# A four-slot weight ring whose split slabs are written over themselves and held until TensorE has read them

## The chip, the core and the metric

The kernel runs on one core of a Trainium2 chip. The metric is the device time of one execution in microseconds (us). Five engines each work through an instruction list of their own: TensorE (PE; its weight loads are listed apart as PEld), VectorE (DVE), ScalarE (ACT), GpSimd (POOL) and SyncE (SP, which here does little but issue DMAs). They meet only through semaphores.

## The reference, cut to what matters

The program is two transformer-like blocks, one after the other, on a single sequence of 256 tokens (272 with 16 meta tokens in the first block). What the change touches is the part of it that multiplies activations with large weight matrices at nearly full fp32 precision:

```
# first block, per layer l of 2
h = h + _rms_norm(merged @ w_out[l], norm_mix_post[l])
f = _conv_ffn(_rms_norm(h, ...), ffn_w_up[l], ffn_conv_w[l], ffn_conv_b[l], ffn_w_down[l])
h = h + _rms_norm(f, norm_ffn_post[l])
# second block, per layer i of 2: two gated feed-forwards around a mixer
x = x + 0.5 * gate * swiglu(h, ffn_w_gate[i, 0], ffn_w_up[i, 0], ffn_w_down[i, 0])
...
def swiglu(h, w_gate, w_up, w_down):
    return (jax.nn.silu(h @ w_gate) * (h @ w_up)) @ w_down
```

`D_MODEL` is 1024 and `D_FF` is 2816.

## The kernel before, in words

**Slabs.** All weights come through one stream of 596 slabs, built by `stream()` (line 85): a slab is 128 output columns of a weight matrix, 128 partitions by 1024 fp32 values (512 KB), or by 1408 (704 KB, `SLOT`) for half a column block of a down projection. The five programs at the end of `build` walk the same list in the same order. Slab n lives in slot n % 4 (`RING` = 4).

**Two kinds of slab.** 204 slabs (attention and mixer projections) are used as they are: TensorE reads `ring` directly (`project`, L292, or L300 and L481). The other 392 are *split*: ScalarE writes a rounded copy into `ring_hi` (`halves`, L659), then the low half, slab minus rounded copy, goes into `ring_lo`, by VectorE for slots 0 to 2 (L1074) and by GpSimd for slot 3 (L1530). TensorE then makes three matmuls per 128 columns, `ring_hi` by the high activations (L311), `ring_hi` by the low ones (L312), `ring_lo` by the high ones (L313), so 24 for a slab of 1024 and 33 for one of 1408. After the last one it raises `slab_used`.

**Split slabs by stage.** For each of two layers: "out" (8 slabs), "up" (44), "down" (16), all on 272 columns. In the second block, on 256 columns: four gated feed-forwards of 44 "gate/up" slabs (`gu`) and 16 "down" slabs (`down2`), and two mixer outputs of 8 (`mix`). Every stage begins at a multiple of 4 in the stream, so slot 3 is always the second slab of an odd pair.

**What sets the order.** The lists are written out by hand. `ahead(n)` (L621) says which slabs are split when slab n comes up in the program: 3 further on in the first block (`LEAD`), 2 in the second (`LEAD_2`). So ScalarE, VectorE and GpSimd each have, in one queue, the split of a later slab and then the work on the results of the current one. The pieces of that work which the prediction speaks of:

- "out": ScalarE copies the result and squares it (L866, L867); TensorE's next use of that PSUM bank, two slabs on, waits for the square.
- "up": ScalarE starts a convolution (L887) and applies gelu (L891), VectorE adds two taps (L1067) and forms the product (L1344), GpSimd splits that product into `hid_hi` and `hid_lo` (L1549, L1551). GpSimd's low half of slot 3 stands in its queue behind that splitting of the pair before.
- `gu`: ScalarE applies silu once a pair (L938), VectorE forms the product (L1389), GpSimd splits it.
- `down2`, `mix`: VectorE adds the result to the stream (L1067), ScalarE squares it (L922). "down": ScalarE copies and squares (L898, L899).

**Loads.** SyncE issues one DMA per slab into `ring` in stream order (L1699). For a slot whose former slab n - 4 was split it waits until the low half of that slab is done; for one that was not split, until TensorE has used it:

```
for n, (name, src, index, cols, cut) in enumerate(STREAM):
    if n >= RING:
        if STREAM[n - RING][4]:
            sp.wait_ge(*at(*split(n - RING)))
        else:
            sp.wait_ge(sems["slab_used"], n - RING + 1)
    sp.dma_start(ring[:, n % RING, 0:cols], d[src][index])...
```

Of the kernel before, what the change touches and what calls it, by code (L numbers as in the profile page):

```python
# [26 lines left out]
RING = 4  # L27
LEAD, LEAD_2 = 3, 2
DOWN_K = NJ // 2
SLOT = DOWN_K * P  # L30
# [30 lines left out]
class Count:  # L61
# [12 lines left out]
    def at(self, sem, *name):  # L74
        return self.sems[sem], self.known[(sem, *name)] if self.known is not None else 1
# [69 lines left out]
def build(nc, d, out):  # L145

    f32, f32r = mybir.dt.float32, mybir.dt.float32r
    ALU, ACT, AX = mybir.AluOpType, mybir.ActivationFunctionType, mybir.AxisListType
    ctx = ExitStack()
    with ctx:  # L150
        mixer_mem, ffn_mem = ExitStack(), ExitStack()

        def sb(name, *shape, where=ctx, dt=f32):
            return where.enter_context(nc.sbuf_tensor(name, [P, *shape], dt))
# [5 lines left out]
        sems = {n: ctx.enter_context(nc.semaphore(n)) for n in names}  # L160
# [7 lines left out]
        u = sb("u", KD, T)  # L168
        y = sb("y", KD, T)
        sq = sb("sq", KD, T)  # L170
        ring = sb("ring", RING, SLOT)
        ada_ring = sb("ada_ring", ADA_RING, D_MODEL)
        cond = sb("cond", D_MODEL)
        ada_junk = sb("ada_junk", D_MODEL)
# [19 lines left out]
        def fx(name, *shape, dt=f32r):  # L194
            return sb(name, *shape, where=ffn_mem, dt=dt)

        ring_hi, ring_lo = fx("ring_hi", RING, SLOT), fx("ring_lo", RING, SLOT)
        hid_hi, hid_lo = fx("hid_hi", NJ, T), fx("hid_lo", NJ, T)
        x_hi, x_lo = fx("x_hi", KD, T), fx("x_lo", KD, T)
        cv_sb = fx("cv_sb", 4, T, dt=f32)  # L200
# [53 lines left out]
        def split(n):  # L254
            return f"split{n % RING}_done", n
# [1432 lines left out]
        def sync_program(sp, c):  # L1688
            at = c.at
            for i in range(2):  # L1690
                sp.dma_start(h[:, 4 * i:4 * i + 4, :], d["h0"][:, 4 * i:4 * i + 4, :]).then_inc(sems[f"h{i}_loaded"], 16)
            sp.dma_start(prm[:, 0, :], d["prm"][0]).then_inc(sems["params0_loaded"], 16)
            for n, (name, src, index, cols, cut) in enumerate(STREAM):
                if n >= RING:
                    if STREAM[n - RING][4]:
                        sp.wait_ge(*at(*split(n - RING)))
                    else:
                        sp.wait_ge(sems["slab_used"], n - RING + 1)
                sp.dma_start(ring[:, n % RING, 0:cols], d[src][index]).then_inc(sems[f"weights{n % RING}_loaded"], 16)  # L1699
            sp.wait_ge(*at(dve_, "out", KD - 1))  # L1700
            sp.dma_start(out, y[:, :, 0:N2]).then_inc(sems["out_stored"], 16)
            sp.wait_ge(sems["out_stored"], 16)

        counted, still = Count(sems), Still()
        for program in (tensor_program, scalar_program, vector_program, gpsimd_program, sync_program):
            program(still, counted)
# [3 lines left out]
        @block.sync  # L1710
        def _(e):
            sync_program(e, c)
# [174 lines left out]
```

## Time and profile before

| | |
|---|---|
| median of 3 runs | 2648.81 us (2642.36 to 2654.8) |
| the profiled execution | 2652.86 us |
| its span | 2651.0 us |
| mean granted TensorE clock | 0.965 |
| TensorE busy | 2465.4 us, 93% |
| VectorE, ScalarE, GpSimd busy | 1253.2, 967.0, 766.7 us |
| weight ring's DMA queue | 333.80 MB, 38.0% of the 16 DMA engines' span |
| all DMA | 429.14 MB, mean 162 GB/s |

The span is the profiled execution from its first to its last instruction; 1.9 us of the measured time lie around it. Busy shares are means over stages that have different limits, so what the change is worth has to be read stage by stage. A timeline row has start, duration, engine, line, operation, output and inputs, count, and in brackets the idle time before it with what ended it. "q" behind an engine's name is its instruction sequencer.

### The profile page before, as it was taken

To read this page: it belongs to the slowest core of one execution; us is meant where nothing else is said; L and a number is where in the kernel's file an instruction comes from. 1 tells how busy PE (TensorE), PEld (TensorE's weight loads), DVE (VectorE), ACT (ScalarE), POOL (GpSimd) and SP (SyncE) were. 2 spreads that over 40 slices of the span, in tenths; PEclk is the share of its full clock that TensorE was granted. 3 is DMA by queue.
4 is the path that set the end of the run, shared out by engine and by line. 5 is a ranking of instruction groups with operands and counts; after the bars stand their busy time and mean duration, and the time that the engine had idled before them with its cause. 6 is when DMAs were issued, how large, how long until landed. Compare 5 with 4: busy or idle time off the path is not lost.

```text
span 2651.0 us, 39196 instructions
## 1 busy us (share of the span) xinstructions
PE 2465.4 (93%) x15944; PEld 2176.2 (82%) x15944; DVE 1253.2 (47%) x2221; ACT 967.0 (36%) x1793; POOL 766.7 (29%) x767
## 2 busy tenths in 40 slices
PE   8999999979997999999889989999799999998998
PEld 6666766769996667766789979998699999977998
DVE  3443643357755434642447654437644344214433
ACT  3333422045532334322045534431444344334442
POOL 2131000024423231100024434524245255210551
PEclk9999989989999999999989999999899999998999
DMA  6555444425565555534425654653355555433563
GB/s 205 155 176 162 163 150 165 139 95 182 190 225 184 142 177 174 180 117 137 149 97 176 201 189 151 196 178 115 124 166 194 166 167 196 158 128 112 183 207 104
DMA packets 116051, 429.14 MB, mean 162 GB/s; under 512 B 14960, under 2 KB 17184, under 8 KB 115745
## 3 DMA queue, kind: packets, MB, share of 16 engines
q1 hardware_dynamic: 87296, 333.80, 38.0%
q0 software_dynamic: 28432, 91.78, 11.5%
q8 instruction: 127, 2.08, 0.3%
q10 hardware_dynamic: 144, 1.07, 0.1%
q14 instruction: 52, 0.42, 0.1%
HBM read 425.48 MB, written 1.10 MB: 161 GB/s over the span
## 4 chain that ended last, share of the span: by engine, by line
PE 54%; DVE 3%; ACT 1%; POOL 1%; issue 1%; POOLq 0%; DVEq 0%; ACTq 0%
PE bank L311 13%; PE bank L313 13%; PE bank L312 13%; PE bank L292 7%; PE bank L481 2%; PE bank L321 2%; PE bank L300 1%; DVE bank L1093 1%; POOL br L1653 0%; PE bank L554 0%; PE bank L431 0%; PE bank L462 0%; PE bank L463 0%; PE bank L568 0%; PE bank L339 0%
## 5 line engine op out<-in xcount | busy, mean ns | idle before, releaser
L311 PE MATMUL bank<-x_hi,ring_hi 128*128 128x256 f32 (+1 forms) x2368 | 686.4, 290 | 64.5 <-DVE x_lo L1315 19.7
L313 PE MATMUL bank<-x_hi,ring_lo 128*128 128x256 f32 (+1 forms) x2368 | 681.9, 288 | 0.0
L312 PE MATMUL bank<-x_lo,ring_hi 128*128 128x256 f32 (+1 forms) x2368 | 681.7, 288 | 0.0
L292 PE MATMUL bank<-u,ring 128*128 128x272 f32 (+1 forms) x2368 | 564.5, 397 | 12.9 <-ACT u L916 7.6
L292 PEld LDWEIGHTS bank<-u,ring 128*128 128x128 f32 x2368 | 453.9, 194 | 116.6 <-issue 30.4
L1074 DVE TENSOR_TENSOR ring_lo<-ring,ring_hi 128x1024 fp32r<-128x1024 f32 (+1 forms) x294 | 436.4, 1491 | 199.8 <-ACT ring_hi L659 199.8
L311 PEld LDWEIGHTS bank<-x_hi,ring_hi 128*128 128x128 f32 x2368 | 455.6, 192 | 70.3 <-issue 41.0
L659 ACT ACTIVATE ring_hi<-ring 128x1024 fp32r<-128x1024 f32 (+1 forms) x392 | 429.9, 1129 | 165.7 <-DVEq L1063 126.9
L313 PEld LDWEIGHTS bank<-x_hi,ring_lo 128*128 128x128 f32 x2368 | 457.4, 193 | 0.0
L1530 POOL TENSOR_TENSOR ring_lo<-ring,ring_hi 128x1024 fp32r<-128x1024 f32 (+1 forms) x98 | 259.6, 2649 | 682.2 <-ACT ring_hi L659 682.2
L312 PEld LDWEIGHTS bank<-x_lo,ring_hi 128*128 128x128 f32 x2368 | 455.7, 192 | 0.0
L313 PE MATMUL bank<-hid_hi,ring_lo 128*128 128x256 f32 (+1 forms) x1056 | 298.8, 283 | 0.0
L311 PE MATMUL bank<-hid_hi,ring_hi 128*128 128x256 f32 (+1 forms) x1056 | 298.5, 283 | 0.0
L312 PE MATMUL bank<-hid_lo,ring_hi 128*128 128x256 f32 (+1 forms) x1056 | 297.6, 282 | 0.0
L1549 POOL CAST hid_hi<-cv_sb 128x256 fp32r<-128x256 f32 (+1 forms) x132 | 162.0, 1227 | 270.2 <-DVE cv_sb L1344 135.9
L1087 DVE CUSTOM_DVE_ANT_0 ada_junk<-ada_ring,cond 128x1024 f32<-128x1024 f32 x144 | 175.8, 1221 | 108.8 <-DMA ada_ring<-in_ada 98.5
L1540 POOL DMA_DIRECT2D ada_ring<-in_ada x144 | 76.9, 535 | 430.0 <-DVE mod L1087 422.6
L312 PEld LDWEIGHTS bank<-hid_lo,ring_hi 128*128 128x128 f32 x1056 | 199.4, 189 | 0.0
L311 PEld LDWEIGHTS bank<-hid_hi,ring_hi 128*128 128x128 f32 x1056 | 198.4, 188 | 0.0
L313 PEld LDWEIGHTS bank<-hid_hi,ring_lo 128*128 128x128 f32 x1056 | 198.2, 188 | 0.0
L1093 DVE RECIPROCAL bank<-std 128x272 f32<-128x272 f32 (+1 forms) x35 | 64.4, 1839 | 186.9 <-ACT std L664 186.9
L1546 POOL DMA_DIRECT2D bias_sb<-bias_lines x144 | 79.1, 557 | 229.0 <-DVE small L1157 137.1
(260 smaller groups left out, 2554.0 us busy)
## 6 DMA issues: line engine op xcount, KB each, us to landing
ring<-in_w_gu SPq DMA_DIRECT2D x192, 512.0 KB, 3.6
ada_ring<-in_ada POOLq DMA_DIRECT2D x144, 512.0 KB, 5.2
ring<-in_w_in SPq DMA_DIRECT2D x136, 512.0 KB, 3.5
ring<-in_ffn_up SPq DMA_DIRECT2D x104, 512.0 KB, 4.1
ring<-in_w_down SPq DMA_DIRECT2D x64, 704.0 KB, 4.3
ring<-in_ffn_down SPq DMA_DIRECT2D x32, 704.0 KB, 5.1
ring<-in_w_branch SPq DMA_DIRECT2D x32, 512.0 KB, 3.3
ring<-in_conv_in SPq DMA_DIRECT2D x20, 512.0 KB, 3.3
```

Source lines behind the costliest of these rows:

```text
L292: m = pe.matmul(b[:, 0:cols], w[:, k * P:(k + 1) * P], x[:, k, 0:cols], start=k == 0, stop=k == KD - 1)
L311: pe.matmul(b[:, 0:cols], ring_hi[:, i, c0], x1, start=first and k == 0, stop=False)
L312: pe.matmul(b[:, 0:cols], ring_hi[:, i, c0], x2, start=False, stop=False)
L313: m = pe.matmul(b[:, 0:cols], ring_lo[:, i, c0], x1, start=False, stop=last and k == nk - 1)
L659: act.activation(ring_hi[:, i, 0:cols], ring[:, i, 0:cols], ACT.Copy).then_inc(*sig(act_, "hi", n))
L1074: dve.tensor_tensor(ring_lo[:, i, 0:cols], ring[:, i, 0:cols], ring_hi[:, i, 0:cols].bitcast(f32), ALU.subtract).then_inc(*sig(*split(n)))
L1087: dve.tensor_tensor_reduce(out=ada_junk[:, :], in0=ada_ring[:, t % ADA_RING, :], in1=cond[:, :], scale=1.0, scalar=0.0, op0=ALU.mult, op1= ...
L1093: dve.reciprocal(bank[b][:, 0:n], std[:, i, 0:n]).then_inc(*sig(dve_, "recip", *name))
L1530: pool.tensor_tensor(ring_lo[:, i, 0:cols], ring[:, i, 0:cols], ring_hi[:, i, 0:cols].bitcast(f32), ALU.subtract).then_inc(*sig(*split(n)))
L1540: pool.dma_start(ada_ring[:, t % ADA_RING, :], d["ada"][l * ADA_TILES + k]).then_inc(sems[f"ada_loaded{t % ADA_RING}"], 16)
L1546: pool.dma_start(bias_sb[0:n, m * 3 + t, c0:c0 + cn], src).then_inc(sems["bias_loaded"], 16)
L1549: pool.tensor_copy(hid_hi[:, j, 0:n], at_j).then_inc(*sig(pool_, "hid_hi", *name))
```

## The change

`ring` and `ring_lo` now have the same addresses: `ring`'s allocation is closed at once and `ring_lo` (same size) is opened in its place, so the low half is written over the slab from which it is computed. `ring_hi` stays as it was, and the memory of the former `ring_lo` is not used for anything. Since TensorE reads the low half out of the slot into which the next slab is loaded, SyncE waits for `slab_used` of slab n - 4 in both cases. `RING`, `ahead` and all instructions of the other four engines stay, in the same order.

```diff
-        ring = sb("ring", RING, SLOT)
+        raw_mem = ExitStack()
+        ring = sb("ring", RING, SLOT, where=raw_mem)
+        raw_mem.close()
+        ring_lo = sb("ring_lo", RING, SLOT, dt=f32r)
...
-        ring_hi, ring_lo = fx("ring_hi", RING, SLOT), fx("ring_lo", RING, SLOT)
+        ring_hi = fx("ring_hi", RING, SLOT)
...
                 if n >= RING:
                     if STREAM[n - RING][4]:
-                        sp.wait_ge(*at(*split(n - RING)))
+                        sp.wait_ge(sems["slab_used"], n - RING + 1)
                     else:
                         sp.wait_ge(sems["slab_used"], n - RING + 1)
```

SyncE's list before, in the first layer's "out" and "up" stages (the names in brackets are the semaphores that a row waits for):

```order
8 L1699 DMA ring<-in_ffn_up 128x1024 [waits split1_done]
9 L1699 DMA ring<-in_ffn_up 128x1024 [waits split2_done]
10 L1699 DMA ring<-in_ffn_up 128x1024 [waits split3_done]
11 L1699 DMA ring<-in_ffn_up 128x1024 [waits split0_done]
12 L1699 DMA ring<-in_ffn_up 128x1024 [waits split1_done]
```

and SyncE's list with the change, there and around it:

```order
5 L1702 DMA ring<-in_w_branch 128x1024 [waits slab_used] x16
6 L1702 DMA ring<-in_ffn_up 128x1024 [waits slab_used] x52
7 L1702 DMA ring<-in_ffn_down 128x1408 [waits slab_used] x16
8 L1702 DMA ring<-in_w_in 128x1024 [waits slab_used] x68
9 L1702 DMA ring<-in_w_branch 128x1024 [waits slab_used] x16
```

No row moved; what changed is the engine for which SyncE waits, which is now always TensorE.

## Rows read from the trace of the kernel before

**Rows 1.** The page's first line: the span.

```profile
span 2651.0 us, 39196 instructions
```

**Rows 2.** Busy time, first "up": stretch, us, PE, PEld, DVE, ACT, POOL, clock, DMA share, GB/s.

```profile
594.00:728.00 134.00, 134.00 (x1066) 134.00 (x1064) 103.01 (x143) 76.27 (x112) 64.29 (x56) 1.00 0.58 184
```

**Rows 3.** The longest wait of TensorE's matmuls: us in total, times, longest.

```profile
PE bank L311 <- DVE x_lo L1315: 19.7, 2, 9.9
```

**Rows 4.** Waits of SyncE's queue: us in total, times, longest.

```profile
SPq L1699 <- DVE ring_lo L1074: 731.2, 291, 26.3
SPq L1699 <- POOL ring_lo L1530: 493.6, 95, 29.8
```

**Rows 5.** Ring loads; stretches 534:568 ("out"), 593:728 ("up"), 1600:1722 (`gu`), 728:795 ("down").

```profile
DMA to landing us min/median/max: 3.1/3.3/4.7
...
DMA to landing us min/median/max: 3.1/4.4/6.3
...
DMA to landing us min/median/max: 3.1/3.6/6.0
...
DMA to landing us min/median/max: 3.2/4.2/8.4
```

**Rows 6.** Timeline of "up", ACT, then DVE, then POOL, 640 to 656 us.

```profile
644.27 0.58 ACT L887 ACTIVATE cv_sb<-bank,prm 128x272 f32<-128x272 f32 x1 [1.50 <-PE bank L313]
645.07 1.05 ACT L659 ACTIVATE ring_hi<-ring 128x1024 fp32r<-128x1024 f32 x1
650.32 0.58 ACT L887 ACTIVATE cv_sb<-bank,prm 128x272 f32<-128x272 f32 x1 [1.50 <-PE bank L313]
...
642.81 2.31 DVE L1074 TENSOR_TENSOR ring_lo<-ring,ring_hi 128x1024 fp32r<-128x1024 f32 x1
645.04 1.02 DVE L1067 SCALAR_TENSOR_TENSOR cv_sb<-bank,prm,cv_sb 128x271 f32<-128x271 f32 x2
646.10 0.44 DVE L1344 TENSOR_TENSOR cv_sb<-cv_sb 128x272 f32<-128x272 f32 x1
646.46 1.22 DVE L1074 TENSOR_TENSOR ring_lo<-ring,ring_hi 128x1024 fp32r<-128x1024 f32 x1
...
640.40 0.41 POOL L1549 CAST hid_hi<-cv_sb 128x272 fp32r<-128x272 f32 x1 [3.70 <-DVE cv_sb L1344]
641.62 2.41 POOL L1530 TENSOR_TENSOR ring_lo<-ring,ring_hi 128x1024 fp32r<-128x1024 f32 x1
646.60 1.34 POOL L1549 CAST hid_hi<-cv_sb 128x272 fp32r<-128x272 f32 x1 [2.57 <-DVE cv_sb L1344]
```

**Rows 7.** Timeline of `gu`: two silus of ACT, then POOL's low half.

```profile
1663.90 0.38 ACT L938 ACTIVATE cv_sb<-bank 128x256 f32<-128x256 f32 x1 [3.40 <-PE bank L313]
1669.58 0.38 ACT L938 ACTIVATE cv_sb<-bank 128x256 f32<-128x256 f32 x1 [3.40 <-PE bank L313]
...
1665.31 2.40 POOL L1530 TENSOR_TENSOR ring_lo<-ring,ring_hi 128x1024 fp32r<-128x1024 f32 x1 [1.55 <-ACT ring_hi L659]
```

**Rows 8.** Timeline of "out", ACT: copy and square of one slab, copy of the next.

```profile
560.82 0.40 ACT L866 ACTIVATE u<-bank 128x272 f32<-128x272 f32 x1 [1.40 <-PE bank L313]
561.11 0.39 ACT L867 ACTIVATE sq<-bank 128x272 f32<-128x272 f32 x1
...
563.85 0.40 ACT L866 ACTIVATE u<-bank 128x272 f32<-128x272 f32 x1 [1.40 <-PE bank L313]
```

**Rows 9.** Timeline of `down2`: ACT's squares a pair apart, two splits, POOL's low half.

```profile
1745.29 0.42 ACT L922 ACTIVATE sq<-h 128x256 f32<-128x256 f32 x1 [4.82 <-DVE h L1067]
1745.61 2.63 ACT L659 ACTIVATE ring_hi<-ring 128x1408 fp32r<-128x1408 f32 x2
1753.07 0.42 ACT L922 ACTIVATE sq<-h 128x256 f32<-128x256 f32 x1 [4.82 <-DVE h L1067]
...
1748.32 3.40 POOL L1530 TENSOR_TENSOR ring_lo<-ring,ring_hi 128x1408 fp32r<-128x1408 f32 x1 [12.51 <-ACT ring_hi L659]
```

**Rows 10.** Timeline, DVE at 586.44 us: a subtraction into another tile.

```profile
586.44 0.44 DVE L1327 TENSOR_TENSOR x_lo<-u,x_hi 128x272 fp32r<-128x272 f32 x1
```

## The prediction

> **What bounds the kernel now.** I read the busy time by stretch first. In "up" TensorE's matmuls fill the whole 134 us of the stretch at a granted clock of 1.00, which is 2.4 GHz [rows 2]; the rest of the split stages look alike once their first slabs are past. Then the waits of TensorE: the longest, 19.7 us in 2 pieces, is for the low activations at the head of a stage [rows 3], and none of the view's 26 rows is a wait for a split slab or for a load. So splitting and loading, the two things that the change touches, are hidden today. What a reader should see next is how far ahead they run. SyncE waits 731.2 us for VectorE's low halves and 493.6 us for GpSimd's [rows 4]: it has nothing to do until a raw slab is split, and then loads the slot again at once, long before TensorE needs it. This lead is what the change gives up.
>
> The time between two slabs, S, is TensorE's own: "out" starts a copy each 3.03 us [rows 8]; in "up" two slabs lie 650.32 - 644.27 = 6.05 apart, 3.03 each [rows 6]; `gu` 5.68 a pair, 2.84 each [rows 7]; `down2` 7.78 a pair, 3.89 each [rows 9]. "down" has 33 matmuls where "out" has 24, so by estimate 4.17.
>
> **What the change removes and adds.** No instruction goes or comes, and none moves. The only new thing in time is SyncE's wait: the load of slab n + 4 starts when TensorE is through with slab n. Between that moment and the first matmul of n + 4 lie three slabs of TensorE's work, 3 S. Into this must fit a load, ScalarE's rounded copy, the low half, and whatever stands in those engines' queues ahead of them. 388 split slabs have a successor four places on; the loads behind unsplit slabs wait for TensorE already. Behind SyncE's waiting load are only later loads of the same ring, which could not start earlier anyhow, since their own slots are used later.
>
> *The load.* Issue to landing has a median of 3.3 us in "out", 4.4 in "up", 3.6 in `gu` and 4.2 in "down" (704 KB and the `ada` loads beside them) [rows 5]. "out" is the stage in which the loads are issued one per slab already, since the split there goes slab by slab; with the change every stage is of that kind. I therefore take 3.3 for 512 KB; bounds 3.1 and 6.3, the ends of the "up" row. For 704 KB I take 4.2, bounds 3.2 and 8.4. The Trainium skill, "DMA: Bandwidth & Descriptors", section "Anatomy of one DMA — SWDGE (gpsimd) path", gives some 2.0 us plus the bytes over 436 GB/s; 512 KB would by estimate take 3.2 us and 704 KB 3.7 (fitted on loads that GpSimd issues; these are SyncE's). By that page the sums below have 0.1 to 0.5 us more room. By the "up" row's median of 4.4 they would have 1.1 less, which is rival A below.
>
> *The low half, in place.* No row shows a subtraction of this size in place. The nearest are VectorE's product written over its own input, 0.44 us [rows 6], and its subtraction into another tile, 0.44 us at the same 128x272 [rows 10]. So in place costs 0: 1.22 us on VectorE, 2.41 on GpSimd [rows 6]. Bounds: 0, and the 2.31 us of a subtraction beside GpSimd's.
>
> Now stage by stage, from t = 0, when slab n - 1 is used and SyncE issues the load of n + 3. I allow 0.1 us from landing to ScalarE and 0.08 from engine to engine, and take 0.1 off each deadline.
>
> - **"up", slot 3 (22 slabs), the tightest.** Slab: lands 3.3, rounded copy (1.05 us) 3.4 to 4.45. But GpSimd splits the product of the pair before first, and that hangs on slab n + 2, loaded 3.03 earlier: rounded copy to 1.42, VectorE's low half 1.50 to 2.72, the two taps 2.64 to 3.66, the product (1.06 after the taps began) 3.70 to 4.14, GpSimd's cast at 4.21, low half 1.22 after the cast began (641.62 - 640.40), at 5.43, done at 7.84 [rows 6]. Deadline 3 x 3.03 - 0.1 = 8.99. Room 1.1 us. This holds with the short cast of 0.41; beside a ring subtraction of VectorE the cast takes 1.34 [rows 6], and the room is 0.2. VectorE's next ring subtraction comes only at 3.03 + 4.53 = 7.56, so I take the short one. In the other slots VectorE is done at 5.8 against 8.99.
> - **"out" (16), and the bank.** ScalarE's queue now holds the rounded copy of j + 3 until 3.4 + 1.05; only then come the copy of slab j and its square, 0.29 and 0.39 us [rows 8], to 5.1. TensorE's slab j + 2 needs that bank at 6.06. Room 0.9.
> - **`gu`, slot 3 (44).** From silu at t = 0: the load, issued 2.84 earlier, lands at 0.46, the copy runs 0.56 to 1.61, GpSimd 1.69 to 4.10 (today it starts at 1665.31 - 1663.90 = 1.41 [rows 7], so 0.3 later). Deadline 5.58, room 1.5. The even slab behind it, loaded from t = 0, is done on VectorE at 5.75 against 8.42: room 2.7.
> - **`down2` (64, 16 of them slot 3).** Lands 4.2, copy 1.32 us to 5.6, GpSimd 3.40 us to 9.1 [rows 9]; deadline 11.57, room 2.5. "down" has 0.8 more. `mix` (16): there the copy stands behind ScalarE's square anyway, and the load has landed before; room over 1.
> - **Heads of stages.** The first four slabs are loaded and split as before; from the fifth the sums above hold.
>
> Each piece is covered, so the sum is **0**: 2651.0 + 1.9 = 2652.9 us for the profiled execution [rows 1]. That one lies 4.1 us above the median of the three runs, 2648.81, and so I forecast **2649**. A measurement of this kernel can tell about 0.5% (13 us) from no change.
>
> **The rivals.**
>
> *A. The ring is a load short (slower).* Mechanism: the loads do not get quicker by being spread out, 4.4 us as in "up" today, and the cast meets VectorE's subtraction. Then GpSimd's low half in "up" starts at 5.43 + 1.1 + 0.93 and ends at 9.87 against 8.99: 0.9 us on 22 slabs, 19 us, all on TensorE's path. "out" would lose 0.2 on some 5 loads, 1 us, and `gu` nothing. That is 2653 + 20 = 2673 by the profile's scale, **2669** by the median's. It decides from a load of 4.4 with the short cast, 3.5 with the long one. For it: the row of "up" itself. Against: the row of "out", and that loads an S apart hardly overlap. At the far end of the rows, 6.3, 6.0 and 8.4 for every load, "up" loses 2.8 on 22, `gu` 1.2 on 44, "out" 2 on some 5, "down" 1 on 8: 61 + 53 + 10 + 8 = 132, 2780.
>
> The Trainium skill, "Perfetto Trace Analysis", section "Optimization Strategy", says that the same gap repeating on the engine that should be saturated can mean that there are too few buffers for the next tile. That rule speaks against the change, which takes buffers away from such an engine; what it would do here is rival A, and no such gap stands in the trace today.
>
> *B. Fewer loads in flight help (faster).* If bunched loads slowed the matmuls or the splits, spreading them would give that back. Against it: "out" with spread loads and "up" with bunched ones have the same 3.03 us per slab. And there is no wait on TensorE in these stages to be shortened. I can price it only at the edge of what is measurable, 0.5%, 2636.
>
> *C. It does not do what it says.* If `ring_lo` lay elsewhere, only SyncE's wait would differ from before, and this is all that has a price above: the same 2649.
>
> **How the numbers follow.** Forecast, with C: 0.78. A: 0.16, of which 0.03 for anything beyond 2676. B: 0.06. Faster 0.06, same 0.78, slower 0.16. The range takes in the forecast with 0.5% below it, and A with some of its upper side: 2636 to 2676. Below it lies about 0.05, above it 0.03.
>
> **What would show it.** Right: SyncE's waits name TensorE's L313 where they named the low halves; ring loads in "up" and `gu` have medians near 3.3; ScalarE now waits for ring loads, some 1.2 us for a slab of "up" (3.03 less 1.05, 0.58 and half of gelu) and 2 us for a pair of `gu`, together well over 200 us; GpSimd's low half in "up" starts about 5.4 after the slab before is used; and TensorE shows no wait for `ring_lo`. Wrong: a gap on TensorE at each fourth slab of "up" in front of an L313, with GpSimd as its releaser (A), or at a bank in "out"; a slab time under 3.03 or 2.84 (B); subtractions into the ring longer than 1.22 where GpSimd is idle.

## The result and the profile after

The changed kernel took 2675.51 us (median of 4 runs, 2668.64 to 2682.28), the kernel before, beside it, 2649.76 (4 runs, 2642.36 to 2654.8): a ratio of 1.0099, 95% interval [1.0058, 1.014]. So the change makes this kernel slower, by about 1% here and by 0.4% in a second comparison of 12 runs (below). The time lies in the predicted range, near its upper end; the side that I forecast, "no change", is wrong. The profiled execution has a span of 2668.3 us at a mean granted clock of 0.960 of full speed; that of before had 2651.0 [rows 1] at 0.965.

First what I had said of the waits. The page's first line, then SyncE's queue (total us, times, longest):

```profile
span 2668.3 us, 39196 instructions
```

```profile
SPq L1702 <- PE bank L316: 1268.1, 388, 33.4
```

All 388 loads into a slot that held a split slab now wait for TensorE; [rows 4] has 386 such waits, for low halves. The waits of ScalarE that name ring loads (before, these were 7.3 us in all):

```profile
ACT ring_hi L662 <- DMA ring<-in_w_gu: 162.0, 100, 3.1
ACT ring_hi L662 <- DMA ring<-in_ffn_up: 128.2, 94, 2.6
...
ACT ring_hi L662 <- DMA ring<-in_ffn_down: 74.8, 27, 6.4
ACT ring_hi L662 <- DMA ring<-in_w_down: 74.5, 41, 3.1
```

The lead of the loads is gone, as it should be: 439.5 us in which ScalarE now stands and waits for them. Ring loads from issue to landing in "up" (593 to 728 us) and `gu` (1620 to 1740):

```profile
DMA to landing us min/median/max: 3.1/3.4/4.4
...
DMA to landing us min/median/max: 3.1/3.3/4.1
```

For the 704 KB loads of "down", 32 in the two layers, the pages of before and of the changed kernel give the median at the end of the line:

```profile
ring<-in_ffn_down SPq DMA_DIRECT2D x32, 704.0 KB, 5.1
...
ring<-in_ffn_down SPq DMA_DIRECT2D x32, 704.0 KB, 4.2
```

In all three stages the loads became quicker when they were spread out (medians of 4.4 and 3.6 before in "up" and `gu` [rows 5]). The 4.2 that [rows 5] has for "down" before is too low: its window holds nine loads of "down" and four of 512 KB that belong to the next stage. Now the engine that sets the time. TensorE's waits, the longest and the only one for a split slab:

```profile
PE bank L314 <- DVE x_lo L1318: 19.7, 2, 9.9
...
PE bank L314 <- DVE ring_lo L1077: 6.6, 5, 2.6
```

The first is what it was [rows 3]. The second is new: 6.6 us in five gaps. All of them lie in the two "down" stages (4.1 us in 3 in the first), always at a slab in slot 0, and none in "up", `gu`, `down2` or "out".

To see how much time that is where, I cut the span at ScalarE's square root of the norm statistics, which closes "up" + "down" at both ends. Its instructions in the timeline of before (start us first):

```profile
583.03 0.49 ACT L664 ACTIVATE std<-bank,small 128x272 f32<-128x272 f32 x1 [3.27 <-PE bank L321]
792.71 0.49 ACT L664 ACTIVATE std<-bank,small 128x272 f32<-128x272 f32 x1 [1.47 <-PE bank L321]
1367.74 0.49 ACT L664 ACTIVATE std<-bank,small 128x272 f32<-128x272 f32 x1 [3.60 <-PE bank L321]
1577.58 0.49 ACT L664 ACTIVATE std<-bank,small 128x272 f32<-128x272 f32 x1 [1.47 <-PE bank L321]
```

and of the changed kernel:

```profile
576.81 0.49 ACT L667 ACTIVATE std<-bank,small 128x272 f32<-128x272 f32 x1 [3.47 <-PE bank L324]
792.16 0.49 ACT L667 ACTIVATE std<-bank,small 128x272 f32<-128x272 f32 x1 [1.47 <-PE bank L324]
1382.38 0.49 ACT L667 ACTIVATE std<-bank,small 128x272 f32<-128x272 f32 x1 [3.44 <-PE bank L324]
1594.42 0.49 ACT L667 ACTIVATE std<-bank,small 128x272 f32<-128x272 f32 x1 [1.47 <-PE bank L324]
```

The differences of these starts, and of the spans:

| stretch | before | after | |
|---|---|---|---|
| start to the first "up" | 583.03 | 576.81 | -6.2 |
| first "up" + "down" | 209.68 | 215.35 | +5.7 |
| second layer up to its "up" | 575.03 | 590.22 | +15.2 |
| second "up" + "down" | 209.84 | 212.04 | +2.2 |
| the rest | 1073.42 | 1073.88 | +0.5 |
| span | 2651.0 | 2668.3 | +17.3 |

7.9 us come from the stages with the gaps. The gaps themselves are 6.6 of them. Behind the longest, 2.57 us at 770.2, stands a stretch at a granted clock of 0.50, which is 1.2 GHz (columns as in [rows 2]):

```profile
770.40:773.80 3.40, 3.40 (x17) 3.40 (x17) 3.40 (x6) 2.27 (x4) 0.00 (x0) 0.50 0.22 91
```

By estimate these 3.40 us at half speed cost another 1.7. The 15.2 come from a stretch that has no gap at a split slab. Its first part in busy time by stretch, of before:

```profile
809.00:938.00 129.00, 116.28 (x580) 88.96 (x580) 64.29 (x152) 45.78 (x117) 28.51 (x54) 0.97 0.65 186
```

and of the changed kernel:

```profile
809.00:946.00 137.00, 124.26 (x580) 94.12 (x580) 64.31 (x152) 45.82 (x117) 28.61 (x54) 0.91 0.60 173
```

The same 580 matmuls, 8.0 us longer to finish, all of it TensorE busy, VectorE and ScalarE unchanged: the granted clock was 0.91 there instead of 0.97, that is, more of the stretch at 1.2 GHz. So the result has two parts, gaps in "down" and a lower granted clock elsewhere, and the experiments go after both.

### How a gap comes about

The chain of waits of the changed kernel, inside the second "down" (start us, length us):

```profile
1551.99 6.60 DMA ring<-in_ffn_down
1558.64 1.26 issue
1559.90 0.38 ACT y L901
...
1560.57 1.28 ACT ring_hi L662
1561.92 3.19 POOL ring_lo L1533
1565.11 5.95 DMA ada_ring<-in_ada
1571.09 1.22 DVE ada_junk L1090
1572.32 1.55 DVE ring_lo L1077
...
1574.00 0.36 PE bank L314
```

Read it from the top. `ada` names weights of another matrix, which GpSimd loads and VectorE multiplies with a vector, piece by piece beside the main work (L1543, L1090). A ring load, of a slab in slot 2, is issued at 1551.99 and takes 6.60. ScalarE rounds it (the line "issue"), copies a result, and then rounds the next slab, of slot 3. GpSimd computes the low half of that one, 3.19 us, and only then issues the three `ada` loads that stand behind it in its program. 5.95 us later the first has landed. VectorE has an `ada` product ahead of its next low half, waits for that load, and only then splits the slab for which TensorE is waiting, in slot 0. The same in the timeline of the first "down":

```profile
723.30 3.23 POOL L1533 TENSOR_TENSOR ring_lo<-ring,ring_hi 128x1408 fp32r<-128x1408 f32 x1
724.51 1.38 ACT L662 ACTIVATE ring_hi<-ring 128x1408 fp32r<-128x1408 f32 x1 [2.83 <-DMA ring<-in_ffn_down]
726.47 1.63 POOL L1543 DMA_DIRECT2D ada_ring<-in_ada  x3
...
731.02 1.23 DVE L1090 CUSTOM_DVE_ANT_0 ada_junk<-ada_ring,cond 128x1024 f32<-128x1024 f32 x1 [9.02 <-DMA ada_ring<-in_ada]
732.18 1.62 DVE L1077 TENSOR_TENSOR ring_lo<-ring,ring_hi 128x1408 fp32r<-128x1408 f32 x1
...
733.94 0.36 PE L314 MATMUL bank<-hid_hi,ring_hi 128*128 128x272 f32 x1 [1.24 <-DVE ring_lo L1077]
```

VectorE idles 9.02 us because the product that comes first in its queue has no data. The slab behind it has been rounded since 725.89 and could have been split for 5.1 of these, and TensorE stands for 1.24. This wait of VectorE was there already; its line for the first "down" (728 to 793 us) of before:

```profile
DVE ada_junk L1087 <- DMA ada_ring<-in_ada: 31.0, 4, 10.6
```

and of the changed kernel (722 to 792):

```profile
DVE ada_junk L1090 <- DMA ada_ring<-in_ada: 36.5, 5, 11.0
```

Before, GpSimd's low half ran so early that the wait ended in time. It cost nothing, but it had used up most of the lead. The timeline of before has the same slab's low half and TensorE's first matmul on it:

```profile
736.29 1.62 DVE L1074 TENSOR_TENSOR ring_lo<-ring,ring_hi 128x1408 fp32r<-128x1408 f32 x1
...
739.28 0.29 PE L311 MATMUL bank<-hid_hi,ring_hi 128*128 128x272 f32 x1
```

The low half ended at 737.91, 1.4 us ahead of TensorE.

### The profile page after: what moved, and what is told of

It is laid out like the page before. It is cut to its first block, busy times and chain, and to the rows that moved or that the text cites. A ratio compares the mean times of both kernels' runs of the same rounds, so it can differ in the third digit from the quotient of the medians.

```text
span 2668.3 us, 39196 instructions
## 1 busy us (share of the span) xinstructions
PE 2472.8 (93%) x15944; PEld 2179.3 (82%) x15944; DVE 1226.6 (46%) x2221; ACT 989.5 (37%) x1793; POOL 705.3 (26%) x767
## 4 chain that ended last, share of the span: by engine, by line
PE 52%; DVE 3%; ACT 2%; DMA 1%; issue 1%; POOL 0%; POOLq 0%; DVEq 0%; ACTq 0%
PE bank L314 13%; PE bank L315 12%; PE bank L316 12%; PE bank L295 7%; PE bank L484 2%; PE bank L324 2%; DVE bank L1096 1%; DMA ada_ring<-in_ada 1%; PE bank L303 1%; DVE ring_lo L1077 0%; PE bank L434 0%; DMA ring<-in_ffn_down 0%; PE bank L422 0%; DVE u L1070 0%; ACT ring_hi L662 0%
## 5 line engine op out<-in xcount | busy, mean ns | idle before, releaser
L316 PE MATMUL bank<-x_hi,ring_lo 128*128 128x256 f32 (+1 forms) x2368 | 678.7, 287 | 0.0
L662 ACT ACTIVATE ring_hi<-ring 128x1024 fp32r<-128x1024 f32 (+1 forms) x392 | 444.9, 1138 | 579.2 <-DMA ring<-in_w_gu 162.0
L295 PE MATMUL bank<-u,ring 128*128 128x272 f32 (+1 forms) x2368 | 570.7, 400 | 11.7 <-ACT u L919 7.6
L1077 DVE TENSOR_TENSOR ring_lo<-ring,ring_hi 128x1024 fp32r<-128x1024 f32 (+1 forms) x294 | 404.7, 1379 | 359.5 <-ACT ring_hi L662 359.1
L316 PEld LDWEIGHTS bank<-x_hi,ring_lo 128*128 128x128 f32 x2368 | 454.7, 192 | 0.0
L316 PE MATMUL bank<-hid_hi,ring_lo 128*128 128x256 f32 (+1 forms) x1056 | 299.4, 284 | 0.0
L1090 DVE CUSTOM_DVE_ANT_0 ada_junk<-ada_ring,cond 128x1024 f32<-128x1024 f32 x144 | 175.9, 1222 | 127.4 <-DMA ada_ring<-in_ada 117.9
L316 PEld LDWEIGHTS bank<-hid_hi,ring_lo 128*128 128x128 f32 x1056 | 199.1, 189 | 0.0
L1543 POOL DMA_DIRECT2D ada_ring<-in_ada x144 | 77.2, 538 | 430.0 <-DVE mod L1090 417.1
L1552 POOL CAST hid_hi<-cv_sb 128x256 fp32r<-128x256 f32 (+1 forms) x132 | 69.5, 526 | 292.1 <-DVE cv_sb L1392 148.9
```

What stands on the lines that cost most here:

```text
L295: m = pe.matmul(b[:, 0:cols], w[:, k * P:(k + 1) * P], x[:, k, 0:cols], start=k == 0, stop=k == KD - 1)
L316: m = pe.matmul(b[:, 0:cols], ring_lo[:, i, c0], x1, start=False, stop=last and k == nk - 1)
L662: act.activation(ring_hi[:, i, 0:cols], ring[:, i, 0:cols], ACT.Copy).then_inc(*sig(act_, "hi", n))
L1077: dve.tensor_tensor(ring_lo[:, i, 0:cols], ring[:, i, 0:cols], ring_hi[:, i, 0:cols].bitcast(f32), ALU.subtract).then_inc(*sig(*split(n)))
L1090: dve.tensor_tensor_reduce(out=ada_junk[:, :], in0=ada_ring[:, t % ADA_RING, :], in1=cond[:, :], scale=1.0, scalar=0.0, op0=ALU.mult, op1= ...
L1543: pool.dma_start(ada_ring[:, t % ADA_RING, :], d["ada"][l * ADA_TILES + k]).then_inc(sems[f"ada_loaded{t % ADA_RING}"], 16)
```

## The experiments

The main theory (the chain; "theory 1" in the expectations): the later wait of SyncE delays GpSimd's low half in "down", with it the `ada` loads, with them VectorE. Against it stood that the ring is a load short in all stages (my rival A, there "rival 3"), and that the place in memory has a price ("rival 2"): in place, or at other addresses, the subtraction or the clock suffers. Where an expectation has 198 us for "up" + "down", it cuts the stretch otherwise; by the square roots the kernel before takes 209.7. Each edit is to the kernel before or to the changed one, as said. "Gaps" are TensorE's waits for split slabs in the profiled execution.

### The wait alone, and in which stage

wait_only, in the kernel before: two rings as there, but the new wait.

```diff
                     if STREAM[n - RING][4]:
-                        sp.wait_ge(*at(*split(n - RING)))
+                        sp.wait_ge(sems["slab_used"], n - RING + 1)
```

> The kernel before with its two rings kept apart, and the new wait alone. Theory 1 (the loss comes from the wait, by way of VectorE's queue in the "down" stage, where its low half stands behind an ada product whose load GpSimd issues behind its own late low half): as slow as the changed kernel, ratio about 1.010, 2675 us. Rival 2 (writing the low half in place, or the new addresses, cost something): clearly under that, 1.000 to 1.005.

Measured: 1.0055 [1.003, 1.0081], 2668.9 us. TensorE's waits:

```profile
PE bank L311 <- DVE ring_lo L1074: 4.6, 6, 1.4
```

"up" + "down" took 212.99 and 212.76 us, 3.3 and 2.9 more than before. The wait alone makes the kernel slower, with the two rings kept. It does so by less than the 1.010 that I expected, and the interval reaches down into what I had given rival 2. What speaks against a price of the place is after_again (below): the changed kernel, which has the wait and the place, lost no more than the wait alone, 1.0036.

hold_only_down, in the kernel before: the new wait only for slots that held slabs of "down".

```diff
-                    if STREAM[n - RING][4]:
+                    if STREAM[n - RING][4] and STREAM[n - RING][0][0] != "down":
```

> Two rings; the new wait for slabs of "down" alone. Theory 1: some 4 to 6 us lost per layer in "down", 8 to 12 us in all, ratio at least 1.003 and up to 1.010. Rival 3: 1.000.

hold_not_down, the counterpart: the new wait in all stages but "down".

```diff
-                    if STREAM[n - RING][4]:
+                    if STREAM[n - RING][0][0] == "down":
```

> Two rings; the new wait for all split slabs but those of "down", which are released as before when split. Theory 1: no gap on TensorE in "down", up plus down back at 198 us a layer, ratio 1.000 (2650 us) if all of the loss hangs on that stage. Rival 3 (late loads in "up" or gate/up, rival A of the prediction): ratio stays near 1.007 to 1.010. Theory 1 with a second part (only some 8 us are gaps in "down", the rest is a lower granted clock in the mixers, which the wait does not touch): 1.000 to 1.006 by the clock of the runs.

Measured: hold_only_down 1.0048 [1.0021, 1.0074], 2668.2 us, gaps of 3.7 us in 3. hold_not_down 1.0039 [1.0018, 1.0061], 2664.5 us, and TensorE's waits in it:

```profile
PE bank L311 <- DVE ring_lo L1074: 4.2, 3, 1.8
...
PE bank L311 <- ACT ring_hi L659: 2.1, 1, 2.1
```

The second was a miss: I expected no gap in "down". The place of its gaps explains most of it. They lie at 737 and 743 us and at 1524 and 1530, within the first 25 us of each "down", and none later; in hold_only_down there is none in the first 33 us of either. The first four loads of "down" go into slots that slabs of "up" held, so the edit delays them, and the first `ada` loads behind them. "Not in 'down'" was drawn by the slab that leaves a slot, where what counts is the slab that comes. (The 2.1 us that the row gives to ScalarE are at a slab whose low half ended at 1524.04, just before TensorE went on at 1524.2.) The second gap of each "down", 1.24 and 1.25 us, is of another kind: there VectorE's low half ran beside GpSimd's and took 4.63 us instead of 1.62. So these two runs agree with the chain, place by place, but as a test of the stage by total time they are weak: the two losses, 16.6 and 12.9 us against the median before of 2651.57, add up to more than the 17.3 of wait_only.

### The chain cut at one link or the other

ada_first, in the changed kernel: GpSimd issues the three loads ahead of its low half and not behind it.

```diff
                 for j in range(KD):
+                    if j % 2 == 0:
+                        ada(3)
                     for hf in range(2):
                         low_halves(("down", l, j, hf))
-                        if j % 2 + hf < 2:
-                            ada(1)
```

> The changed kernel, but in "down" GpSimd issues its three ada loads of two column blocks ahead of its low half instead of behind it. Theory 1: the products no longer wait for a load that left late, TensorE's gaps in "down" (about 8 us in two layers) go, ratio 1.007 or less, and 1.000 if the clock in the mixers follows from the gaps. If what is late in "down" is the ring load itself (5.5 us against 4.2), the gaps stay and the ratio is 1.010.

Measured: 1.0013 [0.999, 1.0036], 2656.0 us. No wait for a low half is left on TensorE; what it has is 0.8 us for rounded copies, at the heads of two `down2` stages. "up" + "down" is 208.83 and 209.0, less than before by 0.8. In the timeline GpSimd issues first and splits then:

```profile
731.23 1.63 POOL L1543 DMA_DIRECT2D ada_ring<-in_ada  x3
732.88 3.25 POOL L1533 TENSOR_TENSOR ring_lo<-ring,ring_hi 128x1408 fp32r<-128x1408 f32 x1
```

and VectorE's wait in the first "down" (722 to 795 us) is

```profile
DVE ada_junk L1090 <- DMA ada_ring<-in_ada: 5.5, 1, 5.5
```

where it was 36.5. The ring is as short as in the changed kernel, every slot is held as long, the 704 KB loads of "down" are even slower (median 5.4 by its page, 4.2 in the changed kernel), and the gaps are gone. That speaks against "a load short" and for the order of the loads.

products_last, in the changed kernel, cuts the other link: VectorE takes its products after the low halves.

```diff
                 for j in range(KD):
                     for hf in range(2):
                         low_halves(("down", l, j, hf))
-                        if j % 2 + hf < 2:
-                            ada(1)
+                    if j % 2:
+                        ada(3)
```

> The changed kernel, with VectorE's three ada products of two column blocks of "down" behind its low halves of these blocks instead of between them; GpSimd's order stays. Theory 1: the low halves no longer stand behind a product whose load left late, gaps in "down" go, ratio 1.003 or less, up plus down 198 us. Rival 5 (what is late is the ring load, slowed by the ada loads beside it): gaps stay, 1.005 or more.

Measured: 1.0002 [0.9982, 1.0022], 2656.1 us; no wait for a low half, 0.7 us for one rounded copy; "up" + "down" 208.97 and 209.23. The two cuts leave the loads, the slots and the memory as the change has them. Either one removes the gaps in "down", which shows the chain at both of these links.

before_ada_first, the edit of ada_first in the kernel before, to see whether it is worth something by itself:

> The kernel before with GpSimd's three ada loads ahead of its low half in "down", nothing else. Theory 1: TensorE has no gap in "down" there, so nothing to win, 0.998 to 1.001. Rival 4 (the earlier ada loads are worth something of their own, and hide a loss of the wait elsewhere): 0.996 or less.

Measured: 1.0007 [0.9983, 1.0031], 2653.6 us, "up" + "down" 209.77 and 209.81, as before. Without the change there is nothing to gain: the wait is hidden there.

ring_of_5, in the changed kernel: a fifth slot, with the engines' shares kept at 3 in 4 and 1 in 4.

```diff
-RING = 4
+RING = 5
...
-            return f"split{n % RING}_done", n
+            return f"split{n % 4}_done", n
...
-                    if n % RING < RING - 1:
+                    if n % 4 < 3:
...
-                    if n % RING == RING - 1:
+                    if n % 4 == 3:
```

> The changed kernel with five slots (GpSimd keeps every fourth slab): a held slot costs one slab less of lead. Theory 1: in "down" loads start about 4 us earlier, GpSimd's low half and the ada loads behind it with them, and gaps of up to 3 us go: ratio 1.003 or less, with four fifths of the former memory for ring and halves. Rival 5: the same here, so this run tells only that the lead is what was lost.

Measured: 1.0019 [0.9998, 1.004], 2658.0 us, no gap, "up" + "down" 208.82 and 208.85. VectorE still waits for `ada` loads, 33.2 us in the first "down", nearly what it waits in the changed kernel. So that wait is harmless once a slot's worth of lead covers it: the chain costs only what it exceeds the lead by. This run by itself would also fit a ring that is a load short.

### The size, and the granted clock

after_again, the changed kernel once more, with 12 runs:

> The changed kernel once more, on the chip of the other runs of this call. Theory 1: like the kernel with the wait alone, ratio 1.005 to 1.010, of which about 9 us at equal granted clock; writing in place adds nothing. Rival 2: clearly above that.

Measured: 1.0036 [1.0013, 1.0058], 2667.1 us (2656.02 to 2678.34), gaps of 6.9 us in 5 and 0.3 more. The interval only touches the first one, [1.0058, 1.014]. All 16 runs of the changed kernel have a mean of 2669.4 us, the 70 of the kernel before beside these eight kernels 2653.8: 15.6 us, 0.6%.

Then one profile each, to compare profiles of the same kernel: before_b and before_c are the kernel before, after_c and after_d the changed one. The 562 us in these expectations are the second layer up to the square root ahead of the one used in this document; the stretch as cut here is 12.8 us longer.

> The kernel before, unchanged, for another profile. Question: the second layer's mixers, which no edit touches, took 562 us in the five profiles with two rings and 570 to 580 in the five with the low half in place, at a lower granted clock. Theory 6 (chance: where the pieces of lower clock fall differs by execution): this or the next profile of this kernel shows 570 or more, or the next ones of the changed kernel show 562. Theory 7 (writing in place or its addresses lower the clock there): 562 here again.

> As before_b. Theory 6: the mixers of the second layer between 562 and 580. Theory 7: 562.

> The changed kernel once more, for its profile. Up plus down 2 to 7 us longer than before in each layer by either theory. Mixers of the second layer: theory 6, anything from 562 to 580; theory 7, 570 or more.

> As after_c. Theory 6: anything from 562 to 580; theory 7: 570 or more.

Measured, with the other kernels (starts of the same square roots as above; "second layer" is that layer up to its "up"; the granted clock of the timed runs is their mean):

| kernel | first "up"+"down" | second layer | second "up"+"down" | gaps | clock, timed runs |
|---|---|---|---|---|---|
| before | 209.68 | 575.03 | 209.84 | 0 | .9654 |
| before_b | 209.71 | 575.09 | 209.85 | 0 | |
| before_c | 209.76 | 575.10 | 209.84 | 0 | |
| before_ada_first | 209.77 | 575.16 | 209.81 | 0 | .9648 |
| after | 215.35 | 590.22 | 212.04 | 6.6 | .9588 |
| after_again | 212.02 | 588.02 | 216.81 | 7.2 | .9625 |
| after_c | 211.56 | 590.30 | 214.47 | 5.9 | |
| after_d | 213.15 | 573.40 | 213.78 | 8.0 | |
| wait_only | 212.99 | 573.59 | 212.76 | 5.2 | .9632 |
| hold_not_down | 213.29 | 573.38 | 213.45 | 6.3 | .9650 |
| hold_only_down | 214.15 | 577.84 | 211.69 | 3.7 | .9632 |
| ada_first | 208.83 | 591.36 | 209.00 | 0.8 | .9647 |
| products_last | 208.97 | 586.02 | 209.23 | 0.7 | .9641 |
| ring_of_5 | 208.82 | 583.01 | 208.85 | 0 | .9623 |

The columns with "up" + "down" are steady: 209.7 to 209.9 in four profiles of the kernel before and of before_ada_first, 211.6 to 216.8 in four of the changed one, 3.3 and 4.4 us more on average. This part is the chain. In all four profiles each gap over 0.5 us stands at a slab in slot 0 of "down", the one behind the first product. This table's profiles have eight gaps of 2.0 to 2.6 us; behind five of them TensorE ran 3.4 us at 1.2 GHz, as shown above, and behind three it did not.

The second layer is another matter. It took 588 to 590 us in three profiles of the changed kernel and 573.4 in the fourth, after_d. It was long, too, in ada_first, products_last and ring_of_5, and short in all kernels with two rings, but for 577.8 in hold_only_down. By the profiles alone the place in memory would look guilty, six of seven against one of seven. Three things stand against that: after_d has the short time with the same addresses; wait_only, with two rings, has a mean clock of .9632 in its timed runs, less than 0.001 above that of after_again (.9625) or ring_of_5 (.9623); and ada_first, products_last and ring_of_5 are within 0.2% of the kernel before in 12 runs each.

So theory 6 has its sign: after_d shows the 562 us of its expectation. What orders all fourteen profiles is the moment at which the clock falls behind the first "down". The longer the second layer is, the more of it runs at 1.2 GHz, from 41.0 us in the shortest to 78.5 in the longest. And in the seven profiles with 573.4 to 575.2 us the clock fell 4.2 to 4.5 us after the square root that closes "down"; in the seven longer ones it fell earlier (2.1 to 3.4 us) or later (4.9 to 5.3). Busy time and clock of before and of ring_of_5, from that square root on:

```profile
792.71:796.85 4.14, 0.00 (x0) 0.00 (x0) 3.58 (x6) 0.49 (x1) 1.14 (x2) 1.00 0.00 0
796.85:807.10 10.25, 3.88 (x9) 2.98 (x10) 1.63 (x4) 2.76 (x9) 9.09 (x11) 0.50 0.00 0
...
790.03:795.30 5.27, 0.00 (x0) 0.00 (x0) 4.72 (x8) 0.49 (x1) 2.27 (x4) 1.00 0.00 0
795.30:805.50 10.20, 4.95 (x11) 3.82 (x12) 0.50 (x2) 2.76 (x9) 9.04 (x11) 0.50 0.04 4
```

A first "up" + "down" that is longer by its gaps, or, as in ring_of_5, 0.9 us shorter, moves the program against the clock's changes. So ring_of_5 without a gap and hold_only_down with two rings have a longer second layer too, and 3.3 to 3.6 us more (after_d, wait_only, hold_not_down) gave the short one again. This order was found after the runs; no run moved that moment alone, so it is not shown to be the cause.

What the clock is worth can be read from the timed runs. Over 170 of them, with one slope for all kernels and a level for each, 0.001 of mean granted clock goes with 2.7 us. At a clock of 0.965 the kernel before is at 2654.9 us by that fit, the changed one at 2658.8 (the 4 runs) and 2660.7 (the 12), wait_only at 2664.3, ada_first at 2655.7, products_last at 2654.6, ring_of_5 at 2652.8. Each level is good to some 1.5 us, that of the 4 runs to 3. So at equal clock the change costs 4 to 6 us, about what its gaps add up to (5.9 to 8.0 us); the remainder of the measured 12.6 us (12 runs) and 25.7 us (4 runs) goes with a lower clock. wait_only stays 9 us up at equal clock, with no more lost in "up" + "down". By estimate 1.8 us of the difference are the slab time in "up", 0.02 us shorter on 88 slabs with one ring (see rival B below); the rest the runs do not say.

No version was clearly faster than the kernel before. ada_first and products_last keep the memory that the change frees and are as fast as the kernel before within their intervals.

## Why the prediction was wrong in its side and right in most steps

- **The waits change place.** Right: SyncE names L316 of the new numbering, the old L313, 388 times; ScalarE waits 290.2 us for ring loads in "up" and "out" (`in_ffn_up`) and in `gu` and `mix` (`in_w_gu`), where I said well over 200 for "up" and `gu`.
- **Loads spread out take 3.3 us.** Right where it decided "up" and `gu`: 3.4 and 3.3.
- **In place costs 0.** Right. Subtractions in "up" of the changed kernel, VectorE's and GpSimd's:

```profile
643.09 1.22 DVE L1077 TENSOR_TENSOR ring_lo<-ring,ring_hi 128x1024 fp32r<-128x1024 f32 x1
...
649.24 2.40 POOL L1533 TENSOR_TENSOR ring_lo<-ring,ring_hi 128x1024 fp32r<-128x1024 f32 x1
```

  as in [rows 6], 1.22 and 2.41.
- **"up" has 1.1 us of room at slot 3.** Right: TensorE waits for no split slab in "up", nor in `gu`, `down2` or "out". The sums for slot 3 can be checked against the trace of the changed kernel, from the end of GpSimd's low half to TensorE's first matmul on the slab: medians of 1.0 us in "up" (I had 1.1), 1.5 in `gu` (1.5), 2.8 in `down2` (2.5) and 3.7 in "down" (3.3). In "up" the low half begins 5.40 us after the load's issue, where I said 5.4. The smallest in "up" is 0.14, so its tightest slab had nothing to spare.
- **"The first four slabs are loaded and split as before."** Not behind a split stage: the first loads of "down" and `down2` go into slots that held split slabs. In this profile that cost nothing; in three others of the changed kernel the first slab of one `down2` has a gap of 0.3 to 0.4 us.
- **"`down`" has 0.8 more (room).** This is the step that failed. The sentence "'down' has 0.8 more" took the sum of `down2`, load, rounded copy, low half, and gave "down" its longer slab. But "down" has something that `down2` has not: VectorE's `ada` products between its low halves, whose loads GpSimd issues behind its own low half. I had counted the `ada` loads as traffic that makes ring loads slower, and not as things that VectorE's queue waits for, although I had written that "whatever stands in those engines' queues ahead of them" must fit. A low half behind a product hangs on a ring load, a rounded copy, GpSimd's low half of another slab, an `ada` load of 5 to 6 us and the product. My sum was for slot 3, where the room was there; the gaps are at slot 0. In the first "down", counted from the square root that opens "up", GpSimd's low half begins 3.1 us later than before (723.30 - 576.81 = 146.49, before 726.41 - 583.03 = 143.38), VectorE's product 2.1 later, and TensorE, which came 0.4 us earlier, stands for 1.24. The room for that slab, in the rows of before shown above, was 739.28 - 737.91 = 1.4 us, not 3.3. In the trace of before stood a row that I did not weigh: VectorE's 31.0 us in 4 waits for `ada` loads. I had read the waits of TensorE and SyncE and found no wait that ends last; this one ended just in time.
- **The 4.2 us for 704 KB.** Right by luck. The row that I took it from mixes two sizes; the loads of "down" had 5.1 before, and by being spread out they came to 4.2. The longest took 7.9, inside the bounds of 3.2 to 8.4, and the one that heads the chain above 6.60.
- **Rival A.** The right side and near the size (2669 us, measured 2667.1 to 2675.5), but another mechanism: its condition, a load of 4.4 us in "up", did not come (3.4), and the gaps were to stand at each fourth slab of "up", with GpSimd as releaser; they stand at each fourth slab of "down", with VectorE. That the range held, which was drawn to take in A, is luck. Its far end of 2780 left out `down2`: at 8.4 us, 4.2 more against a room of 2.5, 16 slabs would have lost 27 us more. The Trainium skill, "Perfetto Trace Analysis", section "Optimization Strategy", links the same gap repeating on the engine that should be busy with too few buffers. The trace agrees in part: a fifth slot removes the gaps (ring_of_5), but so does the order of two instructions with four slots, and the gaps, each at a fourth slab, are uneven, 0.3 to 2.6 us.
- **Rival B, fewer loads in flight help.** Its sign came, a slab time in "up" under 3.03, but not by its mechanism. From one slab's first matmul to the next one's the median is 3.01 us in all seven profiles with one ring and 3.03 in all seven with two, wait_only among them, whose loads are as late. So it goes with the place and not with the loads in flight; why, no run shows. It is why "up" + "down" takes 208.8 to 209.2 us with the gaps removed, where the kernel before takes 209.7 to 209.9: 0.6 to 1 us a layer, too little to be measured in the total.
- **The clock.** No step of mine had it. The sum took every matmul at the duration it had in the profile of before.

## What to carry to other kernels

Before a wait is moved, follow each engine's queue in order, with the loads that another engine issues for it: an instruction off the critical path that waits for data holds up every later one, and room is what is left behind the longest such wait, not behind the engine's own work. The wait to look for is on an engine that nobody waits for today (here 31.0 us on VectorE in one stage). When a tuned kernel gives up lead, see whether the order of one issue or one off-path product can be changed with it, since that cost here as little as a further slot.

## What was not expected of the hardware

**The granted clock differs between executions of one kernel.** The kernel before, 35 runs beside after_again: 2642.74 to 2674.64 us. The longest has a mean granted clock of 0.959 and the shortest 0.970, which at 2.7 us for 0.001 are 30 of the 32 us. A stretch that no edit touches took 573.4 or 590.3 us in two profiles of the same changed kernel. A single profile can therefore put 15 us where they have no cause in the code; stretches must be compared over several profiles, as "up" + "down" were, and with the time that each spends at 1.2 GHz.

**A product of VectorE beside GpSimd's subtraction takes three times as long.** In the timeline of products_last:

```profile
738.69 1.22 DVE L1090 CUSTOM_DVE_ANT_0 ada_junk<-ada_ring,cond 128x1024 f32<-128x1024 f32 x1
740.06 4.02 DVE L1090 CUSTOM_DVE_ANT_0 ada_junk<-ada_ring,cond 128x1024 f32<-128x1024 f32 x1
...
739.04 3.96 POOL L1533 TENSOR_TENSOR ring_lo<-ring,ring_hi 128x1408 fp32r<-128x1408 f32 x1 [11.43 <-ACT ring_hi L662]
```

The product that began 0.35 us ahead of GpSimd's low half took its 1.22 us, and GpSimd's took 3.96 where it takes 3.23 alone. The product that began during the low half took 4.02 and ended 1.08 after it, at 744.08. All six pairs of products_last in "down" are like this (4.01 to 4.03 us). The Trainium skill, "SBUF — State Buffer", section "Who interferes with whom", says that VectorE and GpSimd share one pair of ports, and that it is held exclusively. The trace agrees: whichever came second took longer by most of the time for which the other ran on. In products_last this costs nothing, because the low halves go first.
